# Gate rows of block two, the first layer's second pair of modulation rows, and the last expert's rows: three pieces of work formed in another place

**Profile.** One profiled execution on the slowest core, in us unless ns is written; L12 is line 12 of the kernel. 1 busy time (PEld: TensorE's weight loads), 2 busy tenths in 40 slices (PEclk: granted clock), 3 DMA queues, 4 the chain that ended last, 5 costly groups with the idle time before them and its releaser, 6 DMA issues. The chain is left out here.

```text
span 3951.8 us, 41921 instructions
## 1 busy us (share of the span) xinstructions
PE 3742.7 (95%) x16120; PEld 1710.6 (43%) x16120; DVE 2645.4 (67%) x3492; ACT 918.3 (23%) x1769; POOL 582.7 (15%) x497
## 2 busy tenths in 40 slices
PE   8999978999998999996999999899988999999998
PEld 4444433333333444452333333444575444444443
DVE  6988657888885787846888897355443443444676
ACT  3154322111112134422111111333342100000000
POOL 2000212111110000032111110000120022222541
PEclk9999989999999999998999999999999999999999
DMA  8210048999996401026999997311011111111454
GB/s 325 68 43 0 33 157 343 375 381 372 385 360 246 170 0 43 2 95 257 367 371 384 373 379 278 97 38 32 7 45 65 43 43 43 44 52 43 177 207 163
DMA packets 170965, 682.51 MB, mean 173 GB/s; under 512 B 16784, under 2 KB 62480, under 8 KB 121360
## 3 DMA queue, kind: packets, MB, share of 16 engines
q1 hardware_dynamic: 161264, 646.27, 42.8%
q0 software_dynamic: 9504, 33.56, 3.4%
HBM read 637.83 MB, written 41.94 MB: 172 GB/s over the span
## 5 line engine op out<-in xcount | busy, mean ns | idle before, releaser
L2132 PE MATMUL ps<-w_raw,h_act 128*64 128x512 f32 x2048 | 450.9, 592 | 1.3 <-ACT h_act L2250 1.3
L2187 PE MATMUL ps<-w_down,h_act 128*128 128x512 f32 x960 | 417.2, 592 | 0.6 <-DVE h_act L2374 0.6
L2132 PE MATMUL ps<-w_t,h_act 128*64 128x512 f32 x1536 | 342.0, 594 | 0.0
L3875 PE MATMUL ps<-h_act,arena_two 128*128 128x512 f32 x704 | 313.2, 592 | 1.8 <-ACT h_act L514 1.0
L1103 DVE SCALAR_TENSOR_TENSOR y<-y,par_one 128x1024 f32<-128x1024 f32 x240 | 307.3, 1281 | 3.3
L2187 PEld LDWEIGHTS ps<-w_down,h_act 128*128 128x128 f32 x960 | 180.1, 190 | 217.6 <-issue 215.2
L2132 PEld LDWEIGHTS ps<-w_raw,h_act 128*64 128x64 f32 x2048 | 147.5, 137 | 291.4 <-issue 289.9
L704 PE MATMUL ps<-h_act,arena_a 128*128 128x512 f32 x512 | 225.5, 600 | 13.7 <-ACT h_act L940 9.6
L3875 PE MATMUL ps<-arena_two 128*128 128x512 f32 x528 | 237.3, 592 | 0.0
L2717 PE MATMUL ps<-h_act,arena_two 128*128 128x512 f32 x544 | 235.1, 592 | 1.3 <-DVE h_act L525 1.0
L2374 DVE STREAM_TRANSPOSE h_act<-h_act 32x256 f32<-32x256 f32 x480 | 209.3, 436 | 19.6 <-DVE h_act L2365 0.5
(11 more groups left out here) (534 smaller groups left out, 5740.0 us busy)
## 6 DMA issues: line engine op xcount, KB each, us to landing
w_raw<-in_w_gate SPq DMA_DIRECT2D x128, 1024.0 KB, 7.5
w_raw<-in_w_up SPq DMA_DIRECT2D x128, 1024.0 KB, 10.3
w_down<-in_w_down SPq DMA_DIRECT2D x128, 1024.0 KB, 8.6
arena_two<-in_ffn_w_down SPq DMA_DIRECT2D x44, 1024.0 KB, 4.8
arena_two<-in_ffn_w_up SPq DMA_DIRECT2D x22, 1024.0 KB, 5.0
arena_b<-in_w_ada SPq DMA_DIRECT2D x32, 512.0 KB, 5.4
mod_slot<-in_w_ada_T SPq DMA_DIRECT2D x32, 512.0 KB, 8.2
mod_slot<-in_w_mod_T SPq DMA_DIRECT2D x32, 512.0 KB, 8.7
```

The source lines that it names most:

```text
L2132: last = nc.tensor.matmul(out[w * TOK:(w + 1) * TOK, :], left[:, k, :], right[:, w, k, :], start=begins and k == 0, stop=k == KH1 - 1, ski ...
L2187: last = nc.tensor.matmul(ps[:, 4 + i, :], hidT[:, k * P:(k + 1) * P], down[:, c, k % 2, i * HALF:(i + 1) * HALF], start=(k == 0), stop=(k ...
L3875: last = nc.tensor.matmul(ps[:, q % 8, :], left[:, k, :], right[k], start=k == 0, stop=k == KH - 1)
```

**Timings so far.**

- time, median of 3 runs: 3963.72 us (3959.07 to 3964.86)
- the profiled execution's own time: 3953.93 us
- its span in the profile: 3951.8 us
- TensorE matmul (PE) busy: 3742.7 us, 95%
- VectorE (DVE) busy: 2645.4 us, 67%
- ScalarE (ACT) busy: 918.3 us, 23%
- GpSimd (POOL) busy: 582.7 us, 15%
- DMA, mean over the span: 173 GB/s

**Reference program.**

```python
# first block, for l in range(2), with c_act = silu(c)
mod = c_act @ w_ada[l] + b_ada[l]
shift1, scale1, gate1, shift2, scale2, gate2 = split(mod, 6)      # rows 0..5 of 1024
h = rms_norm(x, norm1_g[l]) * (1 + scale1) + shift1
x = x + gate1 * (concat(attention(h), conv(h)) @ w_out[l])
h2 = rms_norm(x, norm2_g[l]) * (1 + scale2) + shift2
x = x + gate2 * expert_choice_ffn(h2, w_router[l], w_gate[l], w_up[l], w_down[l])
# second block, its own c and weights
mod = c_act_2 @ w_mod + b_mod
sh1, sc1, gt1, sh2, sc2, gt2 = split(mod, 6)
h = rms_norm(x) * (1 + sc1) + sh1
x = x + gt1 * (mix_of_three(h) @ w_out_2)
h = rms_norm(x) * (1 + sc2) + sh2
out = final_norm(x + gt2 * conv_glu_ffn(h))
```

**Change tried.** Three things move. Block two's two gate rows (16 pieces) are loaded, added, totalled and kept in block two's mixing stage, in three slots (`z.hb`), with their loads among the weight loads and their adds between `convolve` and `recur`; layer 1's mixing forms only its own two gates. Rows 3 and 4 of layer 0 (16 pieces) are formed in layer 0's output projection, in four slots: 13 pieces ahead of `whole_tile(0)` and 3 behind it, and the gain that the router needs is made behind them, with TensorE's `constants_row` waiting for it. The last expert's rows are no longer accumulated by the DMA: the old rows are gathered into SBUF ahead of time, DVE adds the result to them, and two plain indirect DMAs write the sums; the stage does not wait for their landing, the next stage's loads of `x_rows` wait on `last_landed`.

```diff
 @contextmanager
-def stage(nc, *names):
+def stage(nc, *names, also=()):
     with ExitStack() as held:
         sems = [held.enter_context(nc.semaphore(n)) for n in names]
         yield sems
-        nc.clear_and_free_semaphores(sems)
+        nc.clear_and_free_semaphores(sems + list(also))
         nc.all_engine_barrier()
...
                 else:
+                    sp.wait_ge(last_landed, 32 * l)
                     load_rows(sp, ar, x_in, entry, range(4))
...
                 dve.wait_ge(mod.added, mod.n_pieces)
-                add_bias(core, l, 3, 2).then_inc(biased, 1)
+                if l:
+                    add_bias(core, l, 3, 2).then_inc(biased, 1)
                 dve.wait_ge(tabled, 5)
...
 RING = 4
+OWN_FIRST = 13
 TILE_PAIRS = (1, 3, 5)
-def out_projection_one(core, together, ar, a, l, w_landed, affT, stored, x_in, x_rows, n_rows_out):
+def out_projection_one(core, together, ar, a, l, w_landed, affT, stored, x_in, x_rows, n_rows_out, own):
...
             sp.dma_start(routers, a["w_router"][l].rearrange("(k p) e -> p k e", p=P)).then_inc(r_loaded, 16)
+            if own is not None:
+                for n in range(own.n_pieces):
+                    own.load(sp, n)
+
             def load_again(t):
...
                 pe.wait_ge(r_loaded, 16)
+                pe.wait_ge(gained, 1)
                 for k in range(KD):
...
-            nc.vector.scalar_tensor_tensor(core.gain[:], core.mod[:, scale_at:scale_at + KD], 1.0, gains,
-                                           ALU.add, ALU.mult).then_inc(gained, 1)
+            def scale_gains():
+                nc.vector.scalar_tensor_tensor(core.gain[:], core.mod[:, scale_at:scale_at + KD], 1.0, gains,
+                                               ALU.add, ALU.mult).then_inc(gained, 1)
+                dve.wait_ge(gained, 1)
+
+            if own is None:
+                scale_gains()
             nc.vector.memset(wr[:, :, N_EXP:], 0.0).then_inc(padded, 1)
-            dve.wait_ge(gained, 1)
             describe(0)
...
                 dve.wait_ge(row_kept, 1)
+            if own is not None:
+                for n in range(OWN_FIRST):
+                    own.add(dve, n)
             whole_tile(0, plain[0], 1)
+            if own is not None:
+                for n in range(OWN_FIRST, own.n_pieces):
+                    own.add(dve, n)
+                dve.wait_ge(own.added, own.n_pieces)
+                add_bias(core, l, 3, 2).then_inc(own.kept, 1)
+                dve.wait_ge(own.kept, 1)
+                scale_gains()
             dve.wait_ge(constant_made, 1)
...
         "reversed", "chosen")
+    had_gathered, summed = together.take("had_gathered", "row_summed")
     with ExitStack() as held:
...
         xe = [core.h[:, i, :] for i in range(2)]
+        had = xe[N_EXP % 2]
         xeT = [core.h[:, 2 + i, :].rearrange("p (k n) -> p k n", k=KD) for i in range(2)]
...
                     else:
+                        nc.gpsimd.indirect_dma_start(had, None, x_rows, bass.IndirectOffsetOnAxis(ap=idx[:, e:e + 1], axis=0),
+                                                     ).then_inc(had_gathered, 16)
                         for i in range(2):
-                            pool.wait_ge(ye_kept, e + i + 1)
+                            pool.wait_ge(summed, i + 1)
                             nc.gpsimd.indirect_dma_start(x_halves, bass.IndirectOffsetOnAxis(ap=halves[:, i:i + 1], axis=0),
-                                                         ye[:, i * HALF:(i + 1) * HALF], None, compute_op=ALU.add).then_inc(scattered, 16)
-                pool.wait_ge(scattered, 16 * (N_EXP + 1))
+                                                         ye[:, i * HALF:(i + 1) * HALF], None).then_inc(last_landed, 16)
...
                                                    ALU.mult, ALU.mult).then_inc(ye_kept, 1)
+                    dve.wait_ge(had_gathered, 16)
+                    dve.wait_ge(ye_kept, final + i + 1)
+                    nc.vector.tensor_tensor(ye[:, cols], ye[:, cols], had[:, cols], ALU.add).then_inc(summed, 1)
                 if closes:
...
                 return ss_rooted, n + 1
+            if what == "total":
+                return mod.kept, n + 1
             if what == "bonus":
...
                 project(5, "YG", 2)
+                mod.total(pe, 0, claim_pair("total", 0))
                 lru_gates(1)
                 project(6, "shift", SHIFT["WA"])
                 project(7, "shift", SHIFT["XG"])
                 lru_gates(2)
                 for q in range(KCC):
                     project(8 + 3 * q, "shift", SHIFT["R", q])
+                    if q == 0:
+                        mod.total(pe, 1, claim_pair("total", 1))
                     project(9 + 3 * q, "shift", SHIFT["K", q])
...
+                sp.wait_ge(last_landed, 32 * DEPTH)
                 for t in range(4):
...
                 sp.dma_start(z.b_s, a["sgu_b_col"]).then_inc(small_loaded, 16)
-                for j in range(4, len(GROUPS)):
+                for n in range(8):
+                    mod.load(sp, n)
+                weights(4, GROUPS[4])
+                weights(5, GROUPS[5])
+                mod.load(sp, 8)
+                weights(6, GROUPS[6])
+                mod.load_bias(sp)
+                mod.load(sp, 9)
+                weights(7, GROUPS[7])
+                for n in range(10, mod.n_pieces):
+                    mod.load(sp, n)
+                for j in range(8, len(GROUPS)):
                     weights(j, GROUPS[j])
...
+                def add_pieces(lo, hi):
+                    for n in range(lo, hi):
+                        mod.add(dve, n)
+
                 convolve(0)
+                add_pieces(0, 5)
                 convolve(1)
+                add_pieces(5, 8)
                 recur(0)
+                add_pieces(8, 12)
+                mod.keep(dve, 0, pair_at["total", 0])
                 convolve(2)
                 recur(1)
+                add_pieces(12, 16)
                 shift(SHIFT["WA"])
                 shift(SHIFT["XG"])
                 recur(2)
+                mod.keep(dve, 1, pair_at["total", 1])
...
         core = Core(nc, ctx)
+        last_landed = ctx.enter_context(nc.semaphore("last_landed"))
         for l in range(DEPTH):
             core.enter(l)
             with Together(nc) as whole, ExitStack() as choice:
-                block_one(core, a, l, a["x"] if l == 0 else x_rows, n_rows, x_rows, choice, whole)
+                block_one(core, a, l, a["x"] if l == 0 else x_rows, n_rows, x_rows, choice, whole, last_landed)
         core.enter(DEPTH)
-        block_two(core, a, x_rows, out)
-
-
-def block_one(core, a, l, x_in, n_rows, x_rows, choice, whole):
+        block_two(core, a, x_rows, out, last_landed)
+
+
+def block_one(core, a, l, x_in, n_rows, x_rows, choice, whole, last_landed):
...
             opening = Opening(core, a, first, held, ar.y[:, 0, :], ar.y[:, KC, PAD:PAD + S], together.take(*Opening.NAMES))
-        second = [(l, 3), (l, 4)] if l == 0 else [(DEPTH, 2), (DEPTH, 5)]
-        mod = Modulation(core, a, [(l, 2), (l, 5)] + second, [ar.x[:, i, :] for i in range(4)], [ar.x[:, 4 + i, :] for i in range(4)],
+        mod = Modulation(core, a, [(l, 2), (l, 5)], [ar.x[:, i, :] for i in range(4)], [ar.x[:, 4 + i, :] for i in range(4)],
                          together.take(*Modulation.names(4)))
-        mix_one(core, ar, a, l, x_in, entry, w_out_landed, mod, opening)
-        out_projection_one(core, together, ar, a, l, w_out_landed, affT, stored, x_in, x_rows, n_rows)
+        mix_one(core, ar, a, l, x_in, entry, w_out_landed, mod, opening, last_landed)
+        with ExitStack() as beside:
+            own = None
+            if l == 0:
+                side = beside.enter_context(nc.sbuf_tensor("mod_side", [P, 2, D], F32, allow_name_mangling=True))
+                own = Modulation(core, a, [(l, 3), (l, 4)], [side[:, 0, :], side[:, 1, :], ar.y[:, KC, 0:D], ar.c[:, KD * D:(KD + 1) * D]], [],
+                                 together.take(*["own_" + n for n in Modulation.names(4)]))
+            out_projection_one(core, together, ar, a, l, w_out_landed, affT, stored, x_in, x_rows, n_rows, own)
     mats = [a["w_gate"][l], a["w_up"][l], a["w_down"][l]]
...
         next_one = a["par_one"][l + 1] if l + 1 < DEPTH else None
-        experts(core, whole, raw, t1, t2, down, landed, mats, affT, stored, idx, gate, n_rows, x_rows, 3 * KD, next_one, following, l + 1 == DEPTH)
-
-
-def block_two(core, a, x_in, out):
+        experts(core, whole, raw, t1, t2, down, landed, mats, affT, stored, idx, gate, n_rows, x_rows, 3 * KD, next_one, following, l + 1 == DEPTH, last_landed)
+
+
+def block_two(core, a, x_in, out, last_landed):
     nc = core.nc
     with ExitStack() as held:
         z = ArenaTwo(core, held)
-        w_landed = held.enter_context(stage(nc, "wa", "wb"))
-        mix_two(core, z, a, x_in, w_landed)
+        mod_names = ["gate_" + n for n in Modulation.names(KCC)]
```

(10 more changed lines are left out.)

**Forecast.** The prediction took TensorE, not VectorE, as the limit in the mixing stages. Its terms, -2 + 0.5 + 4.5 - 4.8, gave about -2 us, near 3962; small gains made it 3961 us, 8 in 10 between 3950 and 3971.

**Outcome.** The kernel needs nearly the same time, 0.22% more.

The changed kernel is slower: 3973.24 us median (3969.21 to 3978.52, 18 runs) against 3965.0 us (3959.07 to 3970.51, 18 runs). The ratio is 1.0022, 95% interval 1.0015 to 1.0028, or 8.2 us.

A forecast was written before the change was run, and what follows sets the result against it.

The forecast's parts named there:

- plus 4.5 us for this stage: Layer 0's output projection: three pieces behind the first tile (3.9 us) plus bias and gain (0.6 us) stall TensorE before the constants row.
- the wait of 17.52 us: Layer 0's output projection: VectorE's wait for the first tile's product, said to hide about 13 pieces at 1.3 us.
- the last expert's rows, minus 4.8 us: End of each layer's experts: landing overlaps the barrier, shortening a 9.0 us path by about 2.4 us, twice.
- block two's gates, about even: Block two's mixing: 16 pieces fit VectorE's idle time for about 0.5 us; two totals move from layer 1, even.
- the strongest way to a slower time: Block two: ninth projection's weights queue behind piece 15, stalling TensorE some 10 us, about 3972 us.
- 2 us from shorter attention loops: Both layers' mixing stages: fewer VectorE operations let TensorE win back idle time, 1 us per layer.
- The last 1 us, small gains at clock and stage starts: Clock and stage starts: small gains that take the forecast from near 3962 to 3961 us.

**Why the prediction was wrong.**

The prediction said 3961 us, hardly changed, with a chance of 0.14 for a kernel slower by over 0.2%; measured were 3973.24 us, 1.0022 of before. The time lies outside the range given (3950 to 3971 us).

**The main cause.** Forming 16 pieces of layer 0's modulation rows in its output projection costs 15.7 us in the traces, 12.0 and 3.8 us by its two steps below. With that part alone put back, the kernel took 3954.27 us, 0.9980 of before, where the changed one has 1.0022: 16.7 us. The pieces and the router's gain behind them run on VectorE in the very microseconds in which GpSimd forms the differences and sums for the tiles. Both read two inputs from SBUF, and each waits for the other: a piece took 2.28 us instead of 1.22, GpSimd's four subtractions 8.56 us instead of 4.93. TensorE's constants row (16 small products for the router) now needs the gain and started 12.0 us later in the stage than before; behind that stall TensorE ran it and most of the next product at the lower clock (granted 0.50), 3.8 us more.

**The failed step: plus 4.5 us for this stage.** The prediction held that the wait of 17.52 us hides 13 pieces at 1.3 us and that three more with bias and gain cost 4.5 us. It priced the pieces by rows of another stage, where GpSimd stood still, and left GpSimd's work in this stage out; it put nothing for the clock. Two things were missed, 11.3 us together:

- The collision, 7.5 us more than foreseen (12.0 less 4.5). By itself it is nearer 9 us, an estimate from rows: at 1.15 us from one piece to the next, the three pieces with bias and gain take 4.1 us behind the first tile's operations, which before ended 0.8 us ahead of the end of TensorE's product, so without a collision the stall would have been about 3 us. The 4.5 us left that overlap out. With six of GpSimd's eight subtractions left out, the kernel was 4.8 us faster than the changed one by the ratios, and the pieces went back to 1.21 us as soon as GpSimd was idle. With all pieces cut to 16 columns, their loads kept, it was 9.9 us faster, so the loads are not the cause; operations of 0.17 us still took up to 1.24 us beside GpSimd there. A sign stood in the trace of before: the one addition of 128x1024 elements with two SBUF inputs that met GpSimd's subtractions took 1.50 us, and GpSimd's four subtractions of that time 5.93 us instead of 4.93.
- The clock, 3.8 us. Constants row and next product took 3.57 and 5.75 us instead of 1.85 and 3.68. Even the stall of 2.99 us in the kernel with all pieces short was followed by 3.57 and 5.13 us. That the clock fell is shown by the granted clock (0.50 from 496.9 to 504.3); a run that filled most of the stall with dummy products had the same slow products, so its share is not isolated by an experiment.

**Why VectorE and GpSimd wait for each other.** By the Trainium skill, SBUF — State Buffer, section "Who interferes with whom", a VectorE instruction with two SBUF inputs contends with a GpSimd instruction that reads SBUF, as the port pair that they share is an exclusive lock; one with at most one SBUF input, outside the modes that use two ports, does not contend. This case's traces agree: 2.28 and 2.18 us for operations with two SBUF inputs beside GpSimd, 1.21 us for the one whose other input lies in PSUM, and a 0.17 us operation held for the 1.2 us of one subtraction.

**Right: the last expert's rows, minus 4.8 us.** From the last product to the next stage's load it took 7.06 us instead of 10.02 at the end of layer 1; the same stretch of layer 0 is 2.7 us shorter. The two stages as a whole are 5.2 us shorter.

**Right in kind: block two's gates, about even.** The pieces fit into VectorE's idle time, and block two grew by 3.2 us, which is the two totals of 1.7 us on TensorE; layer 1's mixing is 2.7 us shorter. With the gates put back in layer 1 the kernel took 3972.5 us, 1.0025: no difference. The worry named as the strongest way to a slower time, a ninth projection that waits for weights queued behind the pieces, did not come true; it started without a wait.

**Not found: 2 us from shorter attention loops.** Layer 1's 2.7 us are no more than the two totals that left it (3.4 us); in all traces its mixing took 424.2 to 426.2 us without block two's gates and 428.6 and 428.9 with them, 3.5 us apart in the mean. The opening with layer 0's mixing took 442.4 and 445.2 us with the pieces in it (before, and the run that put them back) and 441.7 to 445.5 us without. TensorE was the limit there, and fewer operations on VectorE gave it nothing that can be seen. The last 1 us, small gains at clock and stage starts, had no row behind it; the clock went the other way.

The sum from the traces, 15.7 for layer 0's output projection, 5.2 off for the last rows and 0.5 for the gates, 11.0 us, is at the upper end of the measured 5.9 to 11.1 us.

**What to carry to other kernels.**

Before moving VectorE work into an idle gap, look at what GpSimd does in that gap: where both read SBUF twice, count a VectorE operation at the sum of the two, and a tiny one at up to the length of the GpSimd operation it meets. Do not put a value that TensorE needs at once (here a gain of 8 columns) behind work that fills the gap to its end; a stall of 3 us cost as much again in the slow products behind it. And time the parts of a combined change apart: two parts of this one gave 8.0 us, and the third took 16.7 us.

**What the runs showed of the hardware that was not expected.**

- VectorE and GpSimd slow each other by turns: 128x1024 with two SBUF inputs 1.22 to 2.28 us, GpSimd's 128x512 about 1.23 to 2.14 us each (4.93 and 8.56 us for four). An operation of 128x1024 with one input in PSUM kept its 1.21 us. A small operation is not safe beside GpSimd: 128x16 took 0.17 us alone and, by what was left of the subtraction that it met, 0.16 to 1.24 us beside it.
- In the traces with a stall here (2.16 to 10.15 us of idle time) the products behind it ran well below full speed: the constants row 3.57 us for 1.85, the next product 5.1 to 6.3 us for 3.68, at a granted clock of 0.50, the lower of the two levels (1.2 GHz for 2.4). Behind the shortest stall the constants row took 2.68 us: the clock was still full in the stall and for the first 1.0 us of that row, and only then fell. The clock was full again, 3.60 us for 8 products, from the third step on.
- The same code differs by some 10 us from run to run of one kernel (3969.21 to 3978.52 us). In the 109 us that begin 440 us behind block two's first load, the granted clock is from 0.83 to 0.92 in the eight traces. A stage's difference between two single traces says nothing unless the rows show what made it.
